# The split of a weight panel placed among the query rotations, and the min and minus of the stick heads divided around their rests

**Profile.** How to read it: one execution, slowest core, us unless ns; L and a number is a source line. 1 busy time by engine, 2 the same in 40 slices (tenths; PEclk the granted TensorE clock), 3 DMA queues, 4 the chain that set the end, 5 groups by cost and what they waited for, 6 DMA issues and landing times.

```text
span 2837.6 us, 35890 instructions
## 1 busy us (share of the span) xinstructions
PE 2821.9 (99%) x13380; PEld 2347.2 (83%) x13380; DVE 1459.7 (51%) x2128; ACT 1042.4 (37%) x1646; POOL 0.2 (0%) x4
## 2 busy tenths in 40 slices
PE   9999999999999999999999999999999999999998
PEld 7888888888888888888888888888888878888887
DVE  5445255665544424444344565554442565666565
ACT  4232223463332322232223345332232344754474
POOL 0000000000000000000000000000000000000000
PEclk9999999999999999999999999999999999999999
DMA  4323232212222232223323221222323221122112
GB/s 149 103 89 104 88 125 82 82 46 89 97 94 98 96 104 90 96 91 101 104 82 122 83 69 53 96 97 96 103 90 104 97 90 45 46 97 91 59 45 82
DMA packets 69505, 253.41 MB, mean 89 GB/s; under 512 B 7712, under 2 KB 7840, under 8 KB 69152
## 3 DMA queue, kind: packets, MB, share of 16 engines
q1 hardware_dynamic: 67824, 245.41, 26.1%
q10 hardware_dynamic: 1584, 6.64, 0.6%
HBM read 249.92 MB, written 2.10 MB: 89 GB/s over the span
## 4 chain that ended last, share of the span: by engine, by line
PE 95%; DVE 2%; ACT 1%; issue 1%; DMA 1%; ACTq 0%; SPq 0%; DVEq 0%
PE bank L551 26%; PE bank L553 26%; PE bank L552 26%; PE bank L664 1%; PE bank L666 1%; PE bank L736 1%; PE bank L665 1%; PE bank L796 1%; PE bank L936 1%; PE bank L1140 1%; PE bank L849 1%; PE bank L947 1%; PE bank L861 1%; PE bank L1142 1%; DMA raw<-stream 1%
## 5 line engine op out<-in xcount | busy, mean ns | idle before, releaser
L551 PE MATMUL bank<-xh,wh 128*128 128x512 f32 x2368 | 932.3, 394 | 4.2 <-DVE start_l L2517 2.2
L553 PE MATMUL bank<-xh,wl 128*128 128x512 f32 x2368 | 922.9, 390 | 0.0
L552 PE MATMUL bank<-xl,wh 128*128 128x512 f32 x2368 | 922.3, 389 | 0.0
L1767 DVE TENSOR_TENSOR wl<-raw,wh 128x1024 fp32r<-128x1024 f32 x460 | 560.9, 1222 | 314.0 <-ACT wh L1255 313.1
L1255 ACT ACTIVATE wh<-raw 128x1024 fp32r<-128x1024 f32 x460 | 483.0, 1052 | 377.2 <-PE bank L553 224.6
L551 PEld LDWEIGHTS bank<-xh,wh 128*128 128x128 f32 x2368 | 445.1, 188 | 97.7 <-issue 4.6
L553 PEld LDWEIGHTS bank<-xh,wl 128*128 128x128 f32 x2368 | 444.9, 188 | 93.5
L552 PEld LDWEIGHTS bank<-xl,wh 128*128 128x128 f32 x2368 | 445.3, 188 | 91.6 <-issue 1.7
L1280 ACT ACTIVATE sa<-ta 128x512 f32<-128x512 f32 x88 | 55.8, 634 | 638.1 <-DVE ta L1807 638.1
L1807 DVE TENSOR_TENSOR ta<-bank,rstd 128x512 f32<-128x512 f32 x88 | 60.8, 691 | 436.6 <-PE bank L553 436.5
L551 PE MATMUL bank<-uh,wh 128*128 (+1 forms) x704 | 274.0, 389 | 0.4 <-DVE wl L1767 0.4
(11 more groups left out here) (425 smaller groups left out, 2922.3 us busy)
## 6 DMA issues: line engine op xcount, KB each, us to landing
raw<-stream SPq DMA_DIRECT2D x460, 512.0 KB, 3.3
dec<-decay ACTq DMA_DIRECT2D x2, 1024.0 KB, 5.8
out<-x SPq DMA_DIRECT2D x3, 512.0 KB, 2.6
x<-x_t ACTq DMA_DIRECT2D x2, 512.0 KB, 6.3
x<-x_t SPq DMA_DIRECT2D x2, 512.0 KB, 8.2
rp<-rope ACTq DMA_DIRECT2D x2, 512.0 KB, 6.6
g_post<-rows ACTq DMA_DIRECT2D x2, 512.0 KB, 3.7
ffraw<-ff_w ACTq DMA_DIRECT2D x2, 428.0 KB, 10.0
```

The costliest lines, as they stand in the source:

```text
L551: pe.matmul(o, wh[:, s, c], rhs_h, start=first, stop=False)
L552: pe.matmul(o, wh[:, s, c], rhs_l, start=False, stop=False)
L553: return pe.matmul(o, wl[:, s, c], rhs_h, start=False, stop=last)
L1767: dve.tensor_tensor(wl[:, at.slot, :], raw[:, at.raw, :], wh[:, at.slot, :].bitcast(F32), ALU.subtract).then_inc(split_lo, 1)
```

**Starting point.**

| | before |
|---|---|
| median of 3 runs | 2839.62 us (2839.09 to 2840.81) |
| profiled execution | 2839.44 us |
| its span, first to last instruction | 2837.6 us |
| granted TensorE clock, mean | 0.998 |
| TensorE matmul busy | 2821.9 us (99%) |
| VectorE busy | 1459.7 us (51%) |
| ScalarE busy | 1042.4 us (37%) |
| TensorE's share of the chain that ended last | 95% |
| DMA, mean | 89 GB/s |

**Task.**

```python
def mla(cq, ckv, kr, pos, g_q, w_uq, g_kv, w_ukv):
    q = (rmsnorm_2(cq, g_q) @ w_uq).reshape(b, s, MLA_HEADS, MLA_NOPE_DIM + MLA_ROPE_DIM)
    q = jnp.concatenate([q[..., :MLA_NOPE_DIM], rope_2(q[..., MLA_NOPE_DIM:], pos)], axis=-1)
...
def stick_breaking_attention(q, k, v):
...
        z = jnp.einsum('bqhd,bkhd->bhqk', qblk.astype(jnp.float32), kf) * scale
        mask = kpos[None, :] < qpos[:, None]
        log_keep = jnp.where(mask, jax.nn.log_sigmoid(-z), 0.0)
        after = lax.cumsum(log_keep, axis=3, reverse=True) - log_keep
        a = jnp.where(mask, jnp.exp(jax.nn.log_sigmoid(z) + after), 0.0)
        return jnp.einsum('bhqk,bkhd->bqhd', a, vf)
```

**Modification.** On ScalarE and VectorE the split of panel `BT_DK` goes from behind the four rotations into their loop, at head 2. In the stick heads the first piece of min and minus stays ahead of the rests, and the other two go behind them; TensorE waits for those two before key tile 1.

```diff
-        sb_lo = Steps(sem("stick_rest_dve"), "LS", "L0", "L1", "L2")
+        sb_lo = Steps(sem("stick_rest_dve"), "LS0", "L0", "L1", "L2", "LS")
...
                     o = bank[STICK_BANKS[h % 2][b]]
+                    if i == 1:
+                        pe.wait_ge(*sb_lo.at(it, "LS"))
                     for j in range(i, TT) if i else (0, 1, 3, 2):
...
                     act.activation(msw[96:112, :], b[64:80, :], ACT.Copy).then_inc(mla_act.sem, 1)
-
-                ahead(BT_DQ, 3)
+                    if h == MH - 2:
+                        ahead(BT_DQ)
+
+                ahead(BT_DQ + 1, 2)
...
-                for b, c, n in PIECES:
-                    last = dve.scalar_tensor_tensor(out=buf[:, c:c + n], in0=bank[banks[b]][:, 0:n], scalar=0.0,
+
+                def below_zero(i):
+                    b, c, n = PIECES[i]
+                    return dve.scalar_tensor_tensor(out=buf[:, c:c + n], in0=bank[banks[b]][:, 0:n], scalar=0.0,
                                                     in1=buf[:, c:c + n], op0=ALU.min, op1=ALU.subtract)
-                last.then_inc(sb_lo.sem, 1)
+
+                below_zero(0).then_inc(sb_lo.sem, 1)
                 for i, (b, c, n) in enumerate(PIECES):
                     dve.wait_ge(*sb_hi.at(it, f"H{i}"))
                     dve.tensor_tensor(spo[:, c:c + n], spl[:, c:c + n], sph[:, c:c + n].bitcast(F32), ALU.subtract)\
                        .then_inc(sb_lo.sem, 1)
+                below_zero(1)
+                below_zero(2).then_inc(sb_lo.sem, 1)
...
                     elif h >= 2:
                         stick_query(h - 2)
-                ahead(BT_DQ, 2)
+                        ahead(BT_DQ + h - 2)
```

**Effect.** Run time stayed within half a per cent, down by 0.16%.

| | before | after |
|---|---|---|
| median of 19 runs | 2839.47 us (2837.79 to 2840.89) | 2834.54 us (2832.88 to 2835.86) |
| profiled execution | 2839.44 us | 2835.54 us |
| its span | 2837.6 us | 2833.7 us |
| granted clock, 8 to 16 us of the span | 0.79 | 0.57 |
| granted clock, mean | 0.998 | 0.998 |

The ratio of after to before is 0.9984, with a 95% interval of 0.9977 to 0.9991: by the medians 4.9 us are saved, and by the interval between 2.6 and 6.5. These 4.9 us are more than the 3.2 that were forecast, and the median lies 0.7 us under the lower end of the range.

The account below looks back on a forecast made before the run. TensorE was taken to bound the kernel, waiting for VectorE only a few times. Savings of 2.0 us (panel) and 1.2 us (stick heads) made 3.2 us, giving 2836.4 us, range 2835.2 to 2838.6.

Parts of the forecast that it names:

- The panel: First stick key panel: splitting it before the last rotation removes TensorE's wait for its low half; 1.0 us per layer, 2.0 both.
- a delay of the last query: Split between the rotations delays the last query by 1.2 us; part of the strongest opposing case, some 2844 us.
- Min and minus: Stick heads: two of three pieces move behind the rests; 0.9 us earlier start, about 0.6 kept per layer, 1.2 both.
- the feared 0.5 us for every head: Opposing case: later end of min and minus holds up TensorE 0.5 us in each of eight heads; some 2844 us.
- the sum: Both hybrid layers: 2.0 us for the panel plus 1.2 for the stick heads, 3.2 us or 0.11% saved.

**Why the prediction was wrong.**

**The main cause of the saving was named and sized rightly.** The kernel got faster because TensorE had no longer to wait for VectorE at four places, two in each hybrid layer. By stretches of the same matmuls, at full clock, the two waits at the first stick key panel gave 1.06 and 1.18 us (1.18 and 1.30 us before, 0.12 and 0.12 after), and the two at the first stick head's sums 0.6 us each (4.26 us before in the first layer, 3.68 after; in the second 4.26 and 3.67, where before is taken from an execution at full clock). Together that is 3.4 us, against a forecast of 2.0 + 1.2 = 3.2.

**The panel.** The prediction said that the low half would be there before TensorE, and that the second key panel would still be split in time; a delay of the last query it held to be harmless. All this came true: the half was ready 1.9 us before its use, and with the panel's split moved alone 0.12 us were left at both places and no new wait came.

**Min and minus.** The prediction said that the first rest comes 0.9 us earlier, and that a third of it is given back at key tile 1. The trace has just this: the start 0.8 us earlier, 0.3 us of standing at tile 1, and 0.6 us kept. With the division alone the sums took 3.67 and 3.68 us, and undone in one layer 4.26 or 4.27 there. For the other six heads no new wait came, their sums took 3.2 us before and after, and the feared 0.5 us for every head did not show.

**The step that failed is the sum.** The prediction added 2.0 us for the panel and 1.2 for the sums to 3.2. This prices a wait at its idle time and takes the clock behind it for granted. The forecast had read the 0.73 us of idle time, but not the granted clock in the stretch behind it. In two of three traces of the kernel before, the clock fell from 2.4 to near 1.2 GHz behind the wait at the sums of the second hybrid layer, and the sums took 5.69 and 5.84 us; in the third it stayed full and they took 4.26. So the wait cost 0.6 us in one and 2.0 to 2.2 us in the others. Both kernels traced without any wait at the sums (the change, and the division of min and minus alone) have the clock full there. And with the waits put back at 2.17 us in the changed kernel, the clock was low behind the waits at both first heads, and the sums took 7.19 and 8.18 us. In the ten traces of all these kernels the clock fell only four times between 16 us and the last matmul, each time during a wait at the first head's sums or within 0.8 us of its end. The reverse does not hold: the same wait of 0.73 us was followed by a full clock in three of five traces in the second layer and in all five in the first, and the eight waits of 0.90 to 1.03 us at the stick key panel in the four traces that have them were never followed by a low one. The Trainium skill, "TensorE: Matmul & The Clock Gate", section "A second HAM failure mode: psum-queue depth-cycling", says that TensorE idling briefly and often between groups of matmuls makes the clock go to and fro between its two states. The traces here show the fall behind a single brief idle time, of 0.73 us, with no other of over 0.2 us in the 100 us ahead of it.

**What of the 4.9 us this makes.** 3.4 us are the waits, measured directly. Another 1.4 to 1.6 us was the cost of the low clock in the two traces of before that have it, and the change takes away the idle time ahead of it. 3.4 and 1.5 make 4.9, the difference of the medians; that this comes out so exactly is partly luck, as the next terms show. That the median execution of before has the low clock rests on two traces at 2839.44 and 2840.54 us with it, and one at 2836.76 us without it; it is likely but not shown for the runs without a trace. The mean clocks fit: 0.998 or lower in 41 of 72 other executions of before, and in 3 of 19 of after, though a low clock in the first microseconds can give the same mean. The interval of the ratio, 2.6 to 6.5 us, holds 3.2 as well as 4.9. From the last matmul of the latent keys and values in the first hybrid layer to the end, the trace of after took 510.6 us, and the three of before 514.7 at full clock and 515.7 and 516.4 with the low one. So 4.1, 5.1 and 5.8 us are gained, and beside the four waits and the clock there are 0.6, 0.2 and 0.8 us at places that the change does not touch. For the trace at full clock most of it is the wait for weights at the output projection, 1.0 us in the one and 0.5 in the other, and as the other traced kernels have 0.6 to 1.2 us there, with and without the edits, it is not counted. Over this whole stretch the two executions with the low clock took 1.0 and 1.7 us more than the third, where the sums alone took 1.4 and 1.6 us more; the price of the low clock is no better known than that.

**Two things are open.** First, the frequency. Of five traces that have the wait of 0.73 us in the second layer two have the low clock, of five that have it in the first layer none, and of three waits of 2.1 to 2.2 us two. One and the same program shows both, so something that differs between executions decides, and what that is was not found. Second, the medians of the parts. The panel moved alone saved 3.7 us in its median where the trace accounts for 2.2, although both waits at the sums were still there, and ten of its eleven executions had a mean clock of 0.999 or 1.0. So the low clock seems to have become rare without its wait being removed, and that the removal of the wait is what saved the extra 1.5 us is not shown. The kernel with the wait put back in the second layer took 2835.8 us, only 1.3 us more than the change, in another set of runs. The intervals are some 5 us wide. Whether an earlier arrival of TensorE makes the low clock rarer, or this is scatter, was not settled.

**The range.** A low end of 2835.2 us left 1.2 us for everything that the sum did not hold, while the runs of before alone spread over 3.1 us (2837.79 to 2840.89).

**What to carry to other kernels.**

A wait of TensorE has two prices: its idle time, and the clock behind it. Before pricing one, read the granted clock of the few microseconds that follow it, in more than one trace. Where it is near half, something under half of the length of that low stretch comes on top, here 1.4 to 1.6 us for some 3.5 us behind a wait of 0.73. Most waits of this size here had no such price. And where two operations stand ahead of the one that is waited for, ask which of them its reader needs at once and which only later: the same work in another order gave 0.6 us per layer here, and 1.1 us for the panel.

**What the runs showed of the hardware.**

The low clock came and went with one and the same program. Behind the same wait of 0.73 us the granted clock was 0.53 over 3.5 us in one execution of before and 1.00 in another. The clock near the start also sets how late an execution reaches everything behind it: in the stretch from 8 to 16 us it was 1.00 in the fastest traced execution of before (2836.76 us), 0.79 in the one of 2839.44 us, and 0.57 in the traced one of after, which reached the hybrid layers 2.8 us later than the first of these. For a change worth 3 us, one trace of each kernel therefore does not do: their spans have to be compared by stretches of the same matmuls. The Trainium skill, "TensorE: Matmul & The Clock Gate", section "What's actually happening", says that the number of slow matmuls at the start varies from run to run of the same kernel. The starts here agree that it varies, with one difference: the low stretch comes behind a wait of TensorE ahead of the first weight panel, which was 1.92 us in the execution with the full clock and 2.23 and 3.08 us in the two others.
